# Third mixing stage: the gate product from rounded high and low parts, with the second stage's order changed

## The chip, the cores and the metric

The kernel runs on one core of one Trainium2 chip. The metric is the device time of one execution in microseconds (us), as the median over runs. The engines are PE (TensorE), with its weight loads listed apart as PEld; DVE (VectorE); ACT (ScalarE); POOL (GpSimd); and SP (SyncE), which issues most DMAs.

## The reference

The reference is a stack on a 256 x 1024 activation in float32: a feed-forward block (swiglu), a first mixing stage (two kinds of attention), a second feed-forward block, a second mixing stage (`ab_mixer`: a gated linear recurrence and stick-breaking attention), a third feed-forward block, a third mixing stage (`cd_mixer`: a state-space branch and block attention), a fourth feed-forward block and a final norm. The two places that matter here:

```
second:  h = associative_scan(a, b)                 # recurrence, 512 channels
         y_rg = h * gelu(gate)
         w = exp(log_sigmoid(z) + later)            # stick-breaking weights
         y_sb = w @ v
         out = concat([y_rg, y_sb]) @ w_out
third:   y = gelu(s5 state output + d_skip * u)
         y_s5 = y * sigmoid(y @ glu_w + glu_b)      # the gate product: 256 x 512 by 512 x 512
         out = concat([y_s5, attention]) @ w_out
```

The state output is computed group by group in the reference; its gelu `y` and the gate product `y @ glu_w` are the part that the change rewrites.

## The kernel before, in words

All activations stay on the chip. Weights come in 1 MB items (128 x 2048 floats) into two slots of `gu_raw`, issued by SP one after the other; SP issues item g when item g - 2 is split. Each item is split before use: ACT writes a rounded high part (`gu_high`, type fp32r, L1199) and DVE the difference, the low part (`gu_low`, L1848). Activations are split in the same way. A matrix product then is three passes over the pairs of parts, `PASSES` = high by high, high by low, low by high (L334), each at fp32r. A few small products are done in plain f32 instead; the gate product `glu_out` (L1111) is one of them, 16 matmuls of 128 x 128 by 128 x 256.

Every engine has its own program, in an order written out by hand; engines wait for each other by counting semaphores, and an engine works through its own queue strictly in order.

**Second mixing stage** (PE L1011 to L1044, ACT L1695 to L1761, DVE L2386 to L2464). PE runs ten projections (units 0 to 9) into PSUM, with the products of the stick-breaking branch in between: `stick_scores`, `stick_sums` (L968, into the banks `STICK_R`), `stick_values` (L985). Then come eight output units `out_unit(1, j, t, ...)` (L801): four weight items j by two halves t of the rows, 12 matmuls each, into banks `2t + q`. The units j = 0 and 1 read the recurrence's four channels (semaphore `rg_done`), j = 2 and 3 the stick-breaking heads (`sbo_done`). ACT does the exponentials (`stick_exp`, `stick_log`, `stick_weights`), the high parts (`stick_part`, the copies into `oT[0]`, `stick_high`), the evacuation of units 8 and 9 and the high parts of the weights (`next_high`). DVE does the softplus, the low parts (`stick_low`, `low_of`), the exponents (`stick_exponent`), the recurrence's scan and its product with the gate (`rg_y`), and the low parts of the weights (`next_low`).

**Third mixing stage** (PE L1127 to L1160, ACT L1781 to L1828, DVE L2547 to L2573). After the last projection PE runs scores of four heads (`head_scores`), the state products of four chunks (`s5_states`, L1098), the transposes of the probabilities (`head_transposes`), the values (`head_values`) and then `glu_out`. DVE finds the row maxima with the bias (`head_max`, L2109 and L2114), normalises the probabilities (`head_normal`, L2120 and L2124), adds the states to the skip term (`s5_sum`, L2517, which reads PSUM), and splits weights and outputs. ACT does the exponentials, evacuates transposes (`head_pT_out`), applies gelu in place on `yT` (`s5_gelu`, L1806) and the sigmoid (L1819). The gate weights `glu` lie in SBUF since the third feed-forward block. POOL's last instruction in this stage is a subtraction (L2770) at 814 us; what follows in its queue is the final norm.

`hT_both` holds the split input of the projections (4096 floats a partition). It is read until the last projection and written again at the next norm. `oT` are the split outputs, laid over the `dn` buffers: chunks 0 to 3 for the recurrence or the state branch, 4 to 7 for the heads.

The helper on which both stages' low parts rest:

```
def low_of(c, src, name, value, done, dst=hT):
    dve.wait_ge(s[name], value)
    nc.vector.tensor_tensor(dst[1][:, c, :], src, dst[0][:, c, :], ALU.subtract) \
      .then_inc(s[done], 1)
```

Of the kernel before, what the change touches and what calls it, by code (L numbers as in the profile page):

```python
# [29 lines left out]
ACT = mybir.ActivationFunctionType  # L30
ALU = mybir.AluOpType
AX = mybir.AxisListType

P = 128
SEQ = 256
# [39 lines left out]
MIX_IN = (9, 10, 8)  # L75
# [7 lines left out]
HEADS = 4  # L83
# [50 lines left out]
UNITS = [sum(MIX_IN[:m]) + MIX_OUT * m for m in range(4)]  # L134
# [16 lines left out]
def build(nc, a):  # L151
    with ExitStack() as ctx:
# [33 lines left out]
        def bank(i, n=1):  # L186
            return ps[:, i * 512:(i + n) * 512]
# [104 lines left out]
        def in_time(v):  # L292
# [23 lines left out]
            "y_gelu", "glu_psum", "glu_sig", "s5_y", "s5_high", "s5_done",  # L316
# [111 lines left out]
        def s5_rows(c, q):  # L428


            first = 32 * ((q + c // 2 * 2) % 4)
            return slice(first, first + 32)

# [93 lines left out]
        def _(pe):  # L527
# [503 lines left out]
            project(1, 9, False, (1,))  # L1031
            stick_values(0)
            stick_values(1)
            wait_unit(pe, 1, 9)
            out_unit(1, 0, 0, range(4), mixed)
            stick_values(2)
            stick_values(3)
            out_unit(1, 0, 1, range(4), mixed)
# [72 lines left out]
            def glu_out():  # L1111

                pe.wait_ge(s["y_sum"], 4)
                for o in range(4):
                    for k in range(4):
                        if o == 0:
                            pe.wait_ge(s["y_gelu"], k + 1)
                        i = nc.tensor.matmul(bank(6 + o // 2)[:, o % 2 * SEQ:(o % 2 + 1) * SEQ],
                                             glu[:, k, o * P:(o + 1) * P], yT[:, k, :], start=k == 0, stop=k == 3)
                    if o % 2:  # L1120
                        i.then_inc(s["glu_psum"], 1)
# [43 lines left out]
        def _(act):  # L1165
# [377 lines left out]
            def next_high(v):  # L1543

                gu_high(MIX_ITEM[0] + v + 2)
# [138 lines left out]
            def stick_weights(b):  # L1684

                act.wait_ge(s["t_ready"], b + 1)
                nc.scalar.activation(zs[:, b, :, :], zs[:, b, :, :], ACT.Exp).then_inc(s["w_ready"], 1)
# [48 lines left out]
            step.done(act)  # L1736
            for b in range(2, 4):
                stick_log(b)
            next_high(7)
# [8 lines left out]
            for b in range(2):  # L1748
                stick_weights(b)
            act.wait_ge(s["r_psum"], 4)  # L1750
            for c in range(4):
                act.wait_ge(s["rg_y"], c + 1)
                nc.scalar.activation(oT[0][:, c, :], xc[:, c, :], ACT.Copy).then_inc(s["rg_high"], 1)
            evacuate(1, 9, vS[:, :, SEQ:2 * SEQ])
# [48 lines left out]
            def s5_gelu(c):  # L1803

                act.wait_ge(s["y_sum"], c + 1)
                nc.scalar.activation(yT[:, c, :], yT[:, c, :], ACT.Gelu_apprx_tanh).then_inc(s["y_gelu"], 1)  # L1806

# [34 lines left out]
        def _(dve):  # L1842
# [382 lines left out]
            def next_low(v):  # L2225

                gu_low(MIX_ITEM[0] + v + 2)
# [213 lines left out]
            evacuate(1, 7, gg[:, 2:4, :])  # L2441
            for b in range(2, 4):
                stick_softplus(b)
            next_low(7)
# [10 lines left out]
            for b in range(2, 4):  # L2455
                stick_exponent(b)
            dve.wait_ge(s["rg_y"], 4)
            for c in range(4):
                low_of(c, xc[:, c, :], "rg_high", c + 1, "rg_done", oT)
            next_low(9)  # L2460
# [89 lines left out]
            for m in range(HEADS):  # L2550
                head_normal(m)
            for c in range(4):
                if c % 2 == 0:
                    dve.wait_ge(s["y_done"], c + 2)
                s5_sum(c)
# [35 lines left out]
        def _(pool):  # L2591
# [178 lines left out]
            nc.gpsimd.tensor_tensor(s5P3, s5P3, s5P4, ALU.subtract).then_inc(s["s5_sub"], 1)  # L2770
            pool.wait_ge(s["gpost_final"], 16)
# [144 lines left out]
```

## Time and profile before

| | |
|---|---|
| median of 3 runs | 1081.05 us (1080.99 to 1083.29) |
| the profiled execution's own time | 1080.78 us |
| its span in the profile | 1079.0 us |
| PE busy | 1062.5 us, 98% |
| DVE, ACT, POOL busy | 794.7 us (74%), 592.7 us (55%), 217.2 us (20%) |
| second mixing stage, until its last output unit | about 496 to 595 us |
| third mixing stage, until its last output unit | about 783 to 886 us |

The profiled execution's time is 1.8 us above its span; that is what lies around the span. Times in the rows below count from the start of the span. In a timeline a line is a run of instructions of one source line; in square brackets stands how long the engine was idle before it and what released it. The chain is followed back from the last instruction of the program: at each step to what released it, or to the instruction before it on the same engine.

### The profile page before, as it was taken

The numbers are of one execution on the slowest core, as the hardware profiler recorded it, in microseconds if no ns is written. First come the engines' busy times: TensorE is split into PE (matmuls) and PEld (weight loads), VectorE is DVE, ScalarE is ACT, GpSimd is POOL, SyncE is SP. The second block draws the span as 40 slices with busy tenths as digits, with TensorE's granted clock in tenths as the row PEclk, the third lists the DMA queues.
The fourth block names the chain that finished last, engine by engine and source line by source line (L and its number), as shares of the span: only waits on it lengthen the run. The fifth ranks groups of instructions, "written<-read, shape, count | busy, mean of one in ns | idle before, by whom it ended". The sixth has DMA issues, their size and how long they took to land.

```text
span 1079.0 us, 18756 instructions
## 1 busy us (share of the span) xinstructions
PE 1062.5 (98%) x7012; PEld 935.4 (87%) x7012; DVE 794.7 (74%) x1098; ACT 592.7 (55%) x857; POOL 217.2 (20%) x225
## 2 busy tenths in 40 slices
PE   9999999999999999999999999999999999999997
PEld 8888889888788888898998988888899889888886
DVE  5867776897678888766795788777558657777674
ACT  6546444767766445455796644454442765544453
POOL 0006000031069997000000398000000000000001
PEclk9999999999999999999999999999999999999999
DMA  7865455342345646453344655654434235545541
GB/s 263 297 245 201 176 177 202 132 152 80 136 162 191 226 175 233 175 198 115 124 151 156 241 198 184 222 186 175 176 118 159 94 141 192 217 175 186 207 152 39
DMA packets 37025, 189.64 MB, mean 176 GB/s; under 512 B 3824, under 2 KB 4592, under 8 KB 22640
## 3 DMA queue, kind: packets, MB, share of 16 engines
q1 hardware_dynamic: 34528, 181.22, 46.7%
q10 hardware_dynamic: 2160, 6.70, 1.8%
q0 software_dynamic: 288, 1.05, 0.3%
q8 instruction: 33, 0.54, 0.2%
q14 instruction: 16, 0.13, 0.0%
HBM read 187.90 MB, written 1.05 MB: 175 GB/s over the span
## 4 chain that ended last, share of the span: by engine, by line
PE 87%; DVE 6%; ACT 4%; issue 2%; DMA 1%; SPq 0%; DVEq 0%; ACTq 0%
PE ps L577 23%; PE ps L648 19%; PE ps L582 12%; PE ps L689 8%; PE ps L813 6%; PE ps L589 6%; PE ps L609 2%; PE ps L711 1%; DMA gu_raw<-in_wgu 1%; PE ps L537 1%; PE ps L624 1%; PE ps L729 1%; PE ps L636 1%; DVE gu_low L1848 1%; PE ps L778 1%
## 5 line engine op out<-in xcount | busy, mean ns | idle before, releaser
L577 PE MATMUL ps<-hT,gu_high 128*128 128x512 f32 x1152 | 286.8, 391 | 0.0
L577 PEld LDWEIGHTS ps<-hT,gu_high 128*128 128x128 f32 x1152 | 211.5, 188 | 41.6 <-DVE gu_low L1983 0.4
L1983 DVE TENSOR_TENSOR gu_low<-gu_raw,gu_high 128x2048 fp32r<-128x2048 f32 x83 | 195.9, 2361 | 7.5 <-ACT gu_high L1324 4.4
L582 PEld LDWEIGHTS ps<-hT,gu_low 128*128 128x128 f32 x1152 | 157.2, 190 | 11.2
L1324 ACT ACTIVATE gu_high<-gu_raw 128x2048 fp32r<-128x2048 f32 x84 | 160.4, 1910 | 9.3 <-PE ps L589 8.2
L582 PE MATMUL ps<-hT,gu_low 128*128 128x256 f32 x1152 | 160.6, 282 | 0.0
L1300 ACT ACTIVATE ffn_s<-ffn_s 128x256 f32<-128x256 f32 x88 | 36.8, 418 | 180.2 <-DVE ffn_s L1950 144.2
L1987 DVE TENSOR_TENSOR dn_low<-dn_raw,dn_high 128x1024 fp32r<-128x1024 f32 x84 | 112.2, 1336 | 2.7 <-ACT dn_high L1332 2.7
L1965 DVE TENSOR_TENSOR ffn_s<-ps,ffn_s 128x256 f32<-128x256 f32 x72 | 30.6, 424 | 109.0 <-ACT ffn_s L1312 109.0
L1199 ACT ACTIVATE gu_high<-gu_raw 128x2048 fp32r<-128x2048 f32 x37 | 70.8, 1914 | 71.0 <-PE ps L689 41.9
L1332 ACT ACTIVATE dn_high<-dn_raw 128x1024 fp32r<-128x1024 f32 x84 | 88.7, 1056 | 35.8 <-PE ps L648 35.8
L1848 DVE TENSOR_TENSOR gu_low<-gu_raw,gu_high 128x2048 fp32r<-128x2048 f32 x35 | 81.1, 2317 | 31.2 <-ACT gu_high L1199 31.2
L648 PE MATMUL ps<-dn_high,act_high 128*128 128x512 f32 x320 | 100.2, 394 | 1.2 <-DVE act_low L1975 0.9
L648 PE MATMUL ps<-dn_low,act_high 128*128 128x512 f32 x320 | 99.1, 391 | 0.0
L648 PE MATMUL ps<-dn_high,act_low 128*128 128x512 f32 x320 | 98.8, 390 | 0.0
L648 PEld LDWEIGHTS ps<-dn_low,act_high 128*128 128x128 f32 x320 | 60.1, 188 | 13.4
L648 PEld LDWEIGHTS ps<-dn_high,act_low 128*128 128x128 f32 x320 | 60.1, 188 | 13.1
L689 PE MATMUL ps<-hT,gu_high 128*128 128x256 f32 x384 | 70.3, 285 | 0.0
L589 PE MATMUL ps<-hT,gu_high 128*128 128x256 f32 x384 | 70.1, 284 | 0.0
L1306 ACT ACTIVATE ffn_s<-ps 128x256 f32<-128x256 f32 x72 | 27.3, 380 | 76.8 <-PE ps L582 76.7
L648 PEld LDWEIGHTS ps<-dn_high,act_high 128*128 128x128 f32 x320 | 54.9, 190 | 9.0 <-issue 2.4
L589 PEld LDWEIGHTS ps<-hT,gu_high 128*128 128x128 f32 x384 | 60.3, 192 | 0.6
(337 smaller groups left out, 1867.0 us busy)
## 6 DMA issues: line engine op xcount, KB each, us to landing
gu_raw<-in_wgu SPq DMA_DIRECT2D x126, 1024.0 KB, 4.8
dn_raw<-in_wdn SPq DMA_DIRECT2D x88, 512.0 KB, 5.3
x<-in_x SPq DMA_DIRECT2D x2, 512.0 KB, 5.3
gu_raw<-in_wgu SPq DMA_DIRECT2D x2, 512.0 KB, 6.1
scratch<-in_glu ACTq DMA_DIRECT2D x1, 1024.0 KB, 9.3
scratch<-in_biasM ACTq DMA_DIRECT2D x1, 1024.0 KB, 4.9
s5in<-in_s5in ACTq DMA_DIRECT2D x1, 768.0 KB, 4.4
out_x<-scratch SPq DMA_DIRECT2D x3, 256.0 KB, 2.4
```

The source lines that it names most:

```text
L577: nc.tensor.matmul(out, gu[0][:, sl, o:o + P], hT_both[:, k, :, :].rearrange("p a s -> p (a s)"), start=k == 0, stop=False)
L582: i = nc.tensor.matmul(out[:, 0:SEQ], gu[1][:, sl, o:o + P], hT[0][:, k, :], start=False, stop=k == KC - 1)
L589: i = nc.tensor.matmul(out[:, 0:SEQ], gu[pw_][:, sl, o:o + P], hT[px][:, k, :], start=(pw_, px, k) == (0, 0, 0), stop=(pw_, px, k) == (1, ...
L648: i = nc.tensor.matmul(bank(2 * t + half), act_s[px][:, h, t * P:(t + 1) * P], dn[pw_][:, h, half * 512:half * 512 + 512], start=start and ...
L689: i = nc.tensor.matmul(unit_bank(v)[:, h * SEQ:(h + 1) * SEQ], lhsT, rhs, start=(pw_, px, k) == (0, 0, 0), stop=(pw_, px, k) == (1, 0, KC ...
L813: i = nc.tensor.matmul(out, oT[px][:, k, t * P:(t + 1) * P], both, start=(pw_, px, k) == (0, 0, own) and nth == 0, stop=(pw_, px, k) == (1 ...
L1199: nc.scalar.activation(gu[0][:, g % 2, :], gu_raw[:, g % 2, :], ACT.Copy) \
L1324: nc.scalar.activation(gu[0][:, sl, :], gu_raw[:, sl, :], ACT.Copy) \
L1332: nc.scalar.activation(dn[0][:, 1 - h, :], dn_raw[:, 1 - h, :], ACT.Copy) \
L1848: nc.vector.tensor_tensor(gu[1][:, g % 2, :], gu_raw[:, g % 2, :], gu[0][:, g % 2, :], ALU.subtract).then_inc(s["gu_split"], 1)
L1983: nc.vector.tensor_tensor(gu[1][:, sl, :], gu_raw[:, sl, :], gu[0][:, sl, :], ALU.subtract).then_inc(s["gu_split"], 1)
L1987: nc.vector.tensor_tensor(dn[1][:, 1 - h, :], dn_raw[:, 1 - h, :], dn[0][:, 1 - h, :], ALU.subtract) \
```

## The change

In the gate product the 16 plain f32 matmuls become 48 at fp32r, the three passes over high and low parts. The weights' parts are made by POOL: a copy of `glu` to `glu_r[0]` (type fp32r) and a subtraction to `glu_r[1]`, both over the two halves of `hT_both`, and so after the last projection. The gelu output's high part is an ACT copy right behind each gelu, its low part a `low_of` on DVE; both go to chunks 0 to 3 of `oT`. On DVE the first two `s5_sum` move between the second and the third `head_normal`.

In the second stage, PE's output unit (j, t) = (0, 0) moves ahead of all `stick_values`, and (0, 1) between the second and the third of them. On ACT `next_high(7)` moves ahead of the last `stick_log`, and the recurrence's high parts ahead of the first `stick_weights`. On DVE `next_low(7)` moves ahead of the last softplus, and the recurrence's low parts ahead of the last two exponents.

```diff
--- before.py
+++ after.py
@@ -313,7 +313,7 @@
             "gates_read", "z_psum", "z_evac", "z_log", "sp_sum", "sp_high", "sp_ready", "tri_ready", "r_psum", "t_ready",
             "w_ready", "sbo_psum", "sbo_high", "sbo_done",
             "bb_ready", "cc_ready", "bT_psum", "bT_ready", "lag_psum", "lag_ready", "bu_done", "s5_mod", "s5_sub", "s5_dem", "y_done", "y_sum",
-            "y_gelu", "glu_psum", "glu_sig", "s5_y", "s5_high", "s5_done",
+            "y_gelu", "y_high", "y_parts", "glu_high", "glu_split", "glu_psum", "glu_sig", "s5_y", "s5_high", "s5_done",
             "dve_step", "act_step", "pool_step"]}
         gu_loaded = [s["gu_loaded0"], s["gu_loaded1"]]
         dn_loaded = [s["dn_loaded0"], s["dn_loaded1"]]
@@ -430,6 +430,8 @@
 
             first = 32 * ((q + c // 2 * 2) % 4)
             return slice(first, first + 32)
+
+        glu_r = [hT_both[:, 4 * part:4 * part + 4, :, :].rearrange("p k a m -> p k (a m)") for part in range(2)]
 
         def head_bank(m):
 
@@ -1029,13 +1031,15 @@
             stick_sums(2)
             stick_sums(3)
             project(1, 9, False, (1,))
+            wait_unit(pe, 1, 8)
+            out_unit(1, 0, 0, range(4), mixed)
             stick_values(0)
             stick_values(1)
+            pe.wait_ge(s["t_ready"], 4)
+            out_unit(1, 0, 1, range(4), mixed)
             wait_unit(pe, 1, 9)
-            out_unit(1, 0, 0, range(4), mixed)
             stick_values(2)
             stick_values(3)
-            out_unit(1, 0, 1, range(4), mixed)
             for j in range(1, MIX_OUT):
                 for t in range(TT):
                     if (j, t) == (MIX_OUT - 1, 1):
@@ -1111,12 +1115,15 @@
             def glu_out():
 
                 pe.wait_ge(s["y_sum"], 4)
+                pe.wait_ge(s["glu_split"], 1)
                 for o in range(4):
                     for k in range(4):
                         if o == 0:
-                            pe.wait_ge(s["y_gelu"], k + 1)
-                        i = nc.tensor.matmul(bank(6 + o // 2)[:, o % 2 * SEQ:(o % 2 + 1) * SEQ],
-                                             glu[:, k, o * P:(o + 1) * P], yT[:, k, :], start=k == 0, stop=k == 3)
+                            pe.wait_ge(s["y_parts"], k + 1)
+                        for pw_, px in PASSES:
+                            i = nc.tensor.matmul(bank(6 + o // 2)[:, o % 2 * SEQ:(o % 2 + 1) * SEQ],
+                                                 glu_r[pw_][:, k, o * P:(o + 1) * P], oT[px][:, k, :],
+                                                 start=(pw_, px, k) == (0, 0, 0), stop=(pw_, px, k) == (1, 0, 3))
                     if o % 2:
                         i.then_inc(s["glu_psum"], 1)
 
@@ -1734,9 +1741,9 @@
             for b in range(2, 4):
                 stick_exp(b)
             step.done(act)
+            next_high(7)
             for b in range(2, 4):
                 stick_log(b)
-            next_high(7)
             for b in range(2, 4):
                 stick_part(b)
             next_high(8)
@@ -1745,12 +1752,12 @@
                 gv = gg[:, 2 * v:2 * v + 2, :]
                 nc.scalar.activation(gv, gv, ACT.Gelu_apprx_tanh).then_inc(s["gelu_done"], 1)
             evacuate(1, 8, vS[:, :, 0:SEQ])
-            for b in range(2):
-                stick_weights(b)
             act.wait_ge(s["r_psum"], 4)
             for c in range(4):
                 act.wait_ge(s["rg_y"], c + 1)
                 nc.scalar.activation(oT[0][:, c, :], xc[:, c, :], ACT.Copy).then_inc(s["rg_high"], 1)
+            for b in range(2):
+                stick_weights(b)
             evacuate(1, 9, vS[:, :, SEQ:2 * SEQ])
             for b in range(2, 4):
                 stick_weights(b)
@@ -1804,6 +1811,8 @@
 
                 act.wait_ge(s["y_sum"], c + 1)
                 nc.scalar.activation(yT[:, c, :], yT[:, c, :], ACT.Gelu_apprx_tanh).then_inc(s["y_gelu"], 1)
+                act.wait_ge(s["y_gelu"], c + 1)
+                nc.scalar.activation(oT[0][:, c, :], yT[:, c, :], ACT.Copy).then_inc(s["y_high"], 1)
 
             for m in range(2):
                 head_pT_out(m)
@@ -2439,9 +2448,9 @@
                 step.mark(nc.vector.tensor_tensor_scan(xc[:, c, :], rga[:, c, :], rgate[:, c, :], 0.0,
                                                        ALU.mult, ALU.add))
             evacuate(1, 7, gg[:, 2:4, :])
+            next_low(7)
             for b in range(2, 4):
                 stick_softplus(b)
-            next_low(7)
             for b in range(2, 4):
                 stick_low(b)
             for b in range(2):
@@ -2452,11 +2461,11 @@
             for c in range(4):
                 nc.vector.tensor_tensor(xc[:, c, :], xc[:, c, :], gg[:, c, :], ALU.mult) \
                   .then_inc(s["rg_y"], 1)
-            for b in range(2, 4):
-                stick_exponent(b)
             dve.wait_ge(s["rg_y"], 4)
             for c in range(4):
                 low_of(c, xc[:, c, :], "rg_high", c + 1, "rg_done", oT)
+            for b in range(2, 4):
+                stick_exponent(b)
             next_low(9)
             for b in range(4):
                 low_of(4 + b, bank(STICK_OUT[b])[:, 0:SEQ], "sbo_high", b + 1, "sbo_done", oT)
@@ -2547,12 +2556,18 @@
             evacuate(2, 6, kM[:, 2:4, :])
             for m in range(HEADS):
                 head_max(m)
-            for m in range(HEADS):
-                head_normal(m)
+            head_normal(0)
+            head_normal(1)
+            dve.wait_ge(s["y_done"], 2)
+            s5_sum(0)
+            s5_sum(1)
+            head_normal(2)
+            head_normal(3)
+            dve.wait_ge(s["y_done"], 4)
+            s5_sum(2)
+            s5_sum(3)
             for c in range(4):
-                if c % 2 == 0:
-                    dve.wait_ge(s["y_done"], c + 2)
-                s5_sum(c)
+                low_of(c, yT[:, c, :], "y_high", c + 1, "y_parts", oT)
             next_low2(6)
             for m in range(2):
                 low_of(4 + m, head_bank(m), "o_high", PAIRS + m + 1, "o_ready", oT)
@@ -2768,6 +2783,11 @@
             nc.gpsimd.memset(s5s["t"], 0.0).then_inc(s["cc_ready"], 1)
             pool.wait_ge(s["s5_mod"], 2)
             nc.gpsimd.tensor_tensor(s5P3, s5P3, s5P4, ALU.subtract).then_inc(s["s5_sub"], 1)
+            pool.wait_ge(s["cd_loaded"], 32)
+            pool.wait_ge(s["proj_done"], UNITS[2] + MIX_IN[2])
+            nc.gpsimd.tensor_copy(glu_r[0], glu).then_inc(s["glu_high"], 1)
+            pool.wait_ge(s["glu_high"], 1)
+            nc.gpsimd.tensor_tensor(glu_r[1], glu, glu_r[0], ALU.subtract).then_inc(s["glu_split"], 1)
             pool.wait_ge(s["gpost_final"], 16)
             for k in (0, 2):
                 wait_x(pool, 6, k)
```

## Rows read from the trace of the kernel before

**Rows 1.** The page: busy time by engine; the chain that ended last, by engine.

```profile
PE 1062.5 (98%) x7012; PEld 935.4 (87%) x7012; DVE 794.7 (74%) x1098; ACT 592.7 (55%) x857; POOL 217.2 (20%) x225
...
PE 87%; DVE 6%; ACT 4%; issue 2%; DMA 1%; SPq 0%; DVEq 0%; ACTq 0%
```

**Rows 2.** Chain of waits, third stage: start us, us, what.

```profile
842.06 2.87 PE ps L689 x24
...
847.95 0.62 DVE scratch L2124 x2
...
854.94 6.91 PE ps L1118 x32
```

**Rows 3.** Timeline, third stage, PE's weight loads: start us, us, engine, line, instruction.

```profile
848.62 0.42 PEld L839 LDWEIGHTS ps<-ident,scratch 128*128 128x128 f32 x4 [0.23 <-DVE scratch L2124]
...
852.07 0.73 PEld L852 LDWEIGHTS ps<-ffn_s,scratch 128*128 128x128 f32 x4
...
854.67 1.38 PEld L1118 LDWEIGHTS ps<-scratch 128*128 128x128 f32 x7
```

**Rows 4.** Timeline, second stage, PE's weight loads, ACT, DVE; last row the chain's.

```profile
560.36 0.30 PEld L689 LDWEIGHTS ps<-gu_high,hT 128*128 128x128 f32 x2 [0.49 <-DVE gu_low L1848]
...
570.84 0.19 PEld L813 LDWEIGHTS ps<-gu_high,dn_high 128*128 128x128 f32 x1 [0.93 <-ACT scratch L1362]
...
572.15 1.91 ACT L1199 ACTIVATE gu_high<-gu_raw 128x2048 fp32r<-128x2048 f32 x1
...
574.09 2.29 DVE L1848 TENSOR_TENSOR gu_low<-gu_raw,gu_high 128x2048 fp32r<-128x2048 f32 x1 [3.41 <-ACT gu_high L1199]
...
575.37 16.55 PE ps L813 x72
```

**Rows 5.** Timeline, third stage, ACT: evacuation of the last projection; the last gelu.

```profile
844.97 0.84 ACT L1362 ACTIVATE scratch<-ps,small 128x256 f32<-128x256 f32 x2 [0.46 <-PE ps L689]
...
854.23 0.42 ACT L1806 ACTIVATE scratch<-scratch 128x256 f32<-128x256 f32 x1 [0.59 <-DVE scratch L2517]
```

**Rows 6.** Timeline, third stage, DVE: the last two sums; two low parts.

```profile
852.21 1.99 DVE L2517 SCALAR_TENSOR_TENSOR scratch<-scratch,cols,ps 64x256 f32<-64x256 f32 x4 [0.69 <-PE ps L1105]
...
856.43 0.75 DVE L1872 TENSOR_TENSOR dn_low<-ps,dn_high 128x256 fp32r<-128x256 f32 x2
```

**Rows 7.** POOL's groups by form: line, operation, shapes, count, busy us, mean ns.

```profile
L2770 POOL TENSOR_TENSOR chw<-chw,scratch 128x1024 f32<-128x1024 f32 x1 | 2.4, 2406 | 142.2 <-DVE scratch L2525 142.2
...
L2681 POOL TENSOR_SCALAR scratch<-scratch 128x1024 f32<-128x1024 f32 x1 | 1.1, 1097 | 0.1
...
L2742 POOL CAST act_high<-scratch 128x256 fp32r<-128x256 f32 x1 | 0.4, 396 | 0.0
```

**Rows 8.** Timeline, feed-forward blocks, POOL and DVE side by side.

```profile
330.76 0.29 DVE L1973 CAST act_high<-ffn_s 128x256 fp32r<-128x256 f32 x1
331.10 0.42 DVE L1975 TENSOR_TENSOR act_low<-ffn_s,act_high 128x256 fp32r<-128x256 f32 x1
...
340.64 2.40 POOL L2596 TENSOR_TENSOR scratch<-scratch,chw 128x1024 f32<-128x1024 f32 x1
340.74 2.58 DVE L1975 TENSOR_TENSOR act_low<-ffn_s,act_high 128x256 fp32r<-128x256 f32 x1
...
637.81 0.81 POOL L2596 TENSOR_TENSOR chw<-chw,small 128x256 f32<-128x256 f32 x1
638.18 0.59 DVE L1973 CAST act_high<-ffn_s 128x256 fp32r<-128x256 f32 x1
```

**Rows 9.** Timeline, first mixing stage, POOL beside DVE's maxima.

```profile
261.04 0.42 DVE L2243 CUSTOM_DVE_ANT_0 scratch<-ps,scratch 128x256 f32<-128x256 f32 x1 [0.58 <-PE ps L765]
...
261.17 1.43 POOL L2651 TENSOR_TENSOR scratch<-scratch 128x256 f32<-128x256 f32 x2 [11.63 <-ACT scratch L1479]
```

**Rows 10.** Stretches at the end: us, PE, PEld, DVE, ACT, POOL busy, granted clock, DMA.

```profile
1069.00:1074.20 5.20, 2.56 (x12) 1.79 (x10) 3.49 (x7) 3.18 (x8) 3.74 (x3) 1.00 0.00 0
1074.40:1079.00 4.60, 0.00 (x0) 0.00 (x0) 0.60 (x1) 0.64 (x1) 0.60 (x1) 0.71 0.61 228
```

## The prediction

> **What bounds the kernel now.** I read the page first, then the chain of waits in the two mixing stages that the change touches, then the timelines of single engines there. On the page PE is busy 98% of the span and 87% of the chain that ended last is PE [rows 1]. So an edit pays only by shortening PE's own work or one of its few waits, and costs whatever new wait it puts in front of PE.
>
> In the third mixing stage the chain leaves PE and runs on VectorE (DVE), through `head_max` and `head_normal` (L2124) to the transposes; then it is PE up to the gate product (L1118) [rows 2]. The gate product is 32 records in 6.91 us, 0.216 us each, two for each of its 16 matmuls. PE's weight loads show how tight the handover is: the transposes start 0.23 us after they could, released by `head_normal`, and the next group, values and transposes, starts at 852.07 and runs without a gap into the gate product at 854.67 [rows 3]. Here VectorE has no slack.
>
> In the second mixing stage PE waits 0.49 us for the split of the last projection's weights, 0.93 us for ScalarE's evacuation of that projection, and then runs 72 products of the output units from 575.37 on, 0.23 us each. The weights of the next output unit are cast at 572.15 and their low part is there at 576.38 [rows 4].
>
> About 0.2% (2.2 us) is what a measurement of this kernel can tell from no change.
>
> **The change, part by part.**
>
> Second stage. Unit 9's split moves ahead of the softplus, so the 0.49 us wait goes; but softplus, low parts and exponents come 0.1 us later, so the last sums wait for an exponent and 0.4 us of the gain are left. The output unit moves ahead of the values: it no longer waits for the evacuation but for the recurrence's low parts, which VectorE now writes before the last two exponents. ScalarE casts those high parts before its exponentials and waits some 0.4 us for VectorE's products there, so its queue to the next output unit's weights is 1.0 us later: cast until 575.05 instead of 574.07, low part until 577.35 instead of 576.38. PE is through the first output unit and the values at about 576.0 and waits for those weights until 577.4. Before, it came to them 12 products after 575.37, at 578.1 [rows 4]. Gain 0.6 us (0.7 rounded down, since each step carries a hop between engines); between 1.4 (both waits gone, nothing late) and a loss of 0.5 (ScalarE's queue later than I count). What is late next is that split. DMA issues keep their places relative to the splits, and no queue of SP or POOL is passed here.
>
> Gate product. Instead of 32 records at 0.216 us there are 48 products of the kind that takes 2.87 us for 24, 0.1196 each [rows 2]: 5.74 us, so PE's work falls by 1.2 us. But the product needs its left side split and its right side split first.
>
> Right side. ScalarE adds four copies behind the four gelus, VectorE four subtracts. A gelu takes 0.42 [rows 5], and I price the copy like it; a low part takes 0.375 (0.75 for two) [rows 6]. The sums of the first two chunks move ahead, so only the last two matter. They end at 854.2 in the trace [rows 6]; gelu 3 and its copy give about 855.2, the fourth low part about 855.75. PE waits for it with three quarters of the first output block done and has 39 products left: 855.75 + 39 x 0.1196 = 860.4. The old product gave way to the next loads at 861.5 (854.67 + 32 x 0.2135). Gain 1.0 if nothing else is late. The weight split of the first output unit, which now comes behind the low parts, ends at 858.2 and is wanted after 862: it costs nothing. On ScalarE the copies push back the evacuations for heads 2 and 3 and the cast of the second output unit's weights by some 1.6 us; those weights are wanted 24 products (5.4 us) after the first unit's, past 867, and have that room.
>
> Left side. GpSimd (POOL) copies the 128x2048 weights and subtracts. It must wait for all projections, because it writes over hT; ScalarE waits for the same event and starts at 844.97 [rows 5]. The trace has no copy of that size. Bounds: twice the cheap 128x1024 scalar form, 2.2 us, and eight times the 128x256 cast, 3.2 us; I take 2.4, nearer the larger form. The subtract is twice the 128x1024 tensor_tensor of 2.41: 4.8 us [rows 7]. So POOL copies until 847.4 and subtracts from 847.5 to 852.3. Taken by itself this hides: PE wants the product at 854.7. If that cover were gone, each us past 855.7 would cost one. Behind it in POOL's queue stands only the final norm.
>
> It is not by itself, though. When POOL runs a two-input instruction, VectorE's instructions with two SBUF inputs wait to its end: the low part of 0.42 us became 2.58 when POOL's 128x1024 instruction started 0.10 us ahead of it. The 128x256 cast of 0.29, with one SBUF input, became 0.59 behind one of 0.81 [rows 8]. VectorE's fused bias-and-maximum, which reads PSUM, ran its 0.42 us beside POOL undisturbed [rows 9]. `head_normal`'s passes over probabilities (L2124) read one SBUF tensor, and two of 128x256 take 0.62 [rows 2]: 0.31 each, the cast's rate, so I count them with the cast. The first is due at 847.95, inside the subtract. It waits until 852.3, and about 0.15 more if the tiny scalings behind the maxima wait too: 4.5 us late.
>
> Then the stage follows with PE in order. First transposes at 853.1 instead of 848.62 (PE idle since 848.4); from there to the last state products, which end before 852.07, it was 3.4 us, so they end at 856.5 [rows 3]. The last two sums, 2.0 us [rows 6], run 856.7 to 858.7, the fourth low part ends at 860.2. PE's values and transposes (2.6 us) are done by 859.1 and do not count. Gate product: 860.25 + 39 x 0.1196 = 864.9 against 861.5. That is a loss of 3.4 us, 4.4 of it the wait. All PE work behind it follows almost without gaps, so it stays in the time.
>
> On POOL against VectorE the rows give the whole wait. The Trainium skill (GPSIMD Engine Reference, Key points) speaks only of contention between the two on SBUF; read as sharing in turns, it would give a smaller loss, which is the third rival.
>
> Sum: -0.6 + 3.4 = +2.8 us on the profiled execution of 1080.78, whose span is 1079.0. The median is 0.27 above it: 1081.05 + 2.8 = **1083.9**. Its own range is 1083.0 to 1085.2: from a stage-two gain of 1.4 to one of nothing, and a copy of up to 3.2.
>
> **The rivals.**
>
> 1. The split hides (not slower). The place is POOL's subtract against `head_normal`; it decides whether L2124 waits for it at all. If one-tensor passes with a per-row factor get through, PE's transposes stay at 848.6, both gains stand, -1.0 - 0.6 = -1.6: 1079.5. For it: no row shows L2124's own form beside POOL, and POOL is idle all through this stage now. Against it: its rate equals the cast's, and the cast waits. Even then four low parts with two SBUF inputs come at 854, when POOL should be done. It turns to a loss once the wait passes 1.6 us.
>
> 2. The wait and the clock. PE would sit idle 4.7 us. The granted clock of the last 4.6 us of the trace, in which PE runs nothing, is 0.71, a mix of the two levels 2.4 and 1.2 GHz; in the 5.2 us before, which hold the last 2.6 us of matmuls, it is 1.00 [rows 10]. So an idle of about this length can lose it. Behind the idle stand 2.5 us of transposes and state products on the path, which at half rate take 2.5 more: 1083.9 + 2.5 = 1086.4. Against it: the end row does not say at which moment it fell, and the 2.6 us of idle ahead of that stretch lost nothing. The Trainium skill (TensorE: Matmul & The Clock Gate, Part 1) says that an idle array goes back to half rate; the end row agrees.
>
> 3. Shared by turns. POOL and VectorE both run, each slower: eight passes of 0.31 doubled, about 1.3 us of it ahead of the last state products. -1.6 + 1.3 = -0.3: 1080.8. Against it: the 2.58 row, where the small instruction got nothing until the long one ended.
>
> **How the numbers follow.** Forecast 0.50, clock rival 0.17, hidden split 0.20, shared turns 0.13. The range needs the first two and the larger part of the others: it reaches from the centre of the hidden split, 1079.4, to nearly the clock case, 1086.2, and leaves out about half of the one and half of the other, some 0.18. Faster by over 0.2% is below 1078.9: a quarter of the hidden split, 0.06 with what shared turns add. Slower is above 1083.2: four fifths of the forecast (0.40) and the clock case (0.17), 0.57. Within 0.2%: 0.37.
>
> **What would show it.** Right: on POOL two instructions from about 845 to 852; VectorE's L2124 group with one instruction of some 4 us (or a small one in front of it); PE's weight loads of the head transposes with an idle of over 4 us ahead; the gate product 48 records in about 5.7 us, with a short wait for its low parts; the output unit of stage two ahead of the values and a wait of about 1.4 us for the next unit's weights. Wrong: L2124 at its 0.62 for two while POOL's subtract runs; a POOL subtract well under 4.8 us; a granted clock below 1.00 behind the idle (rival 2); or PE waiting at the gate product for POOL's split itself, which I count as ready.

## The result, and the profile after

The changed kernel takes 1085.34 us (median of 10 runs) beside 1082.14 us of the kernel before (10 runs, taken in turn with it). The ratio is 1.0029, with a 95% interval of [1.0020, 1.0037]: slower, by 2.2 to 4.0 us. One of the ten executions took 1754 us at a mean granted clock of 0.556; the ratio is that of the other nine, whose median is 1085.15 us. The profiled execution took 1085.15 us (span 1083.3 us), 4.4 us more than the execution that the prediction was worked on.

The page of the changed kernel, the lines that answer to [rows 1]:

```profile
PE 1063.3 (98%) x7028; PEld 937.2 (87%) x7028; DVE 800.0 (74%) x1102; ACT 594.6 (55%) x861; POOL 225.0 (21%) x227
...
PE 84%; DVE 8%; ACT 4%; issue 2%; DMA 1%; SPq 0%; DVEq 0%; ACTq 0%
```

DVE has 2 points more of the chain and PE 3 fewer. PE is busy 0.8 us longer, though the gate product got shorter; the clock below explains that. The chain of waits of the third stage (start us, us, what) shows the place where DVE came in:

```profile
847.41 3.90 DVE stat L2123
...
851.41 0.63 DVE scratch L2133 x2
...
852.08 1.97 PE ps L841 x8
854.05 3.52 PE ps L1109 x128
...
860.46 5.76 PE ps L1124 x48
```

The step of 3.90 us is L2123, the last line of `head_max`: it multiplies two numbers per partition by -1. Before it was 0.17 us, on another line number (timeline of DVE in the kernel before):

```profile
847.68 0.17 DVE L2114 TENSOR_SCALAR stat<-stat 128x2 f32<-128x2 f32 x1
```

The timelines of POOL and of DVE in the changed kernel (start us, us, engine, line, instruction) show what it waits for:

```profile
844.79 1.89 POOL L2788 CAST hT<-scratch 128x2048 fp32r<-128x2048 f32 x1 [28.49 <-PE ps L691]
846.76 4.53 POOL L2790 TENSOR_TENSOR hT<-scratch,hT 128x2048 fp32r<-128x2048 f32 x1
```

```profile
846.48 0.22 DVE L2123 TENSOR_SCALAR stat<-stat 128x2 f32<-128x2 f32 x1
846.62 0.41 DVE L2118 CUSTOM_DVE_ANT_0 bb<-ps,scratch 128x256 f32<-128x256 f32 x1
...
846.96 0.41 DVE L2118 CUSTOM_DVE_ANT_0 bb<-ps,scratch 128x256 f32<-128x256 f32 x1
...
847.41 3.90 DVE L2123 TENSOR_SCALAR stat<-stat 128x2 f32<-128x2 f32 x1
851.22 0.15 DVE L2129 RECIPROCAL stat<-stat 128x2 f32<-128x2 f32 x1
851.41 0.61 DVE L2133 TENSOR_SCALAR scratch<-scratch,stat 128x256 f32<-128x256 f32 x2
```

POOL's subtract ends at 846.76 + 4.53 = 851.29, the scaling at 847.41 + 3.90 = 851.31. Ahead of it the fused maxima (L2118), which read PSUM and one SBUF tensor, run beside POOL at their 0.41 us, the one at 846.96 wholly beside the subtract. The passes over the probabilities (L2133) come after the subtract and take their usual 0.61 for two.

PE's weight loads, which answer to [rows 3], and PE beside the granted clock (stretch, us, busy us of PE, PEld, DVE, ACT, POOL, granted clock, DMA):

```profile
852.08 1.57 PEld L841 LDWEIGHTS ps<-ident,scratch 128*128 128x128 f32 x8 [3.96 <-DVE scratch L2133]
```

```profile
848.00:850.00 2.00, 0.28 (x21) 0.12 (x9) 2.00 (x1) 0.00 (x0) 2.00 (x1) 1.00 0.00 0
850.00:852.00 2.00, 0.00 (x0) 0.00 (x0) 1.96 (x5) 0.65 (x3) 1.28 (x1) 0.72 0.00 0
852.00:854.00 2.00, 1.92 (x11) 1.58 (x12) 1.93 (x9) 1.04 (x3) 0.00 (x0) 0.50 0.00 0
854.00:856.00 2.00, 2.00 (x81) 2.00 (x84) 0.95 (x5) 1.88 (x3) 0.00 (x0) 0.50 0.03 8
856.00:858.00 2.00, 2.00 (x62) 1.80 (x55) 0.36 (x1) 1.55 (x4) 0.00 (x0) 0.57 0.00 0
858.00:860.00 2.00, 2.00 (x14) 1.72 (x13) 1.91 (x6) 1.18 (x3) 0.00 (x0) 1.00 0.00 0
```

PE is idle for 3.96 us (0.23 in [rows 3]). While it is idle the clock falls to half (0.72 in the stretch from 850), and PE does the transposes and the second state products at 1.2 GHz: the clock is full again only in the stretch that begins at 858. The gate product itself, 48 records in 5.76 us on the chain, runs at full clock and waits for nothing.

In the second stage PE's two larger waits of [rows 4], 0.49 and 0.93 us, are gone. What is left of waits there (PE's weight loads):

```profile
571.76 0.20 PEld L995 LDWEIGHTS ps<-scratch 128*64 128x64 f32 x4 [0.35 <-ACT scratch L1694]
...
577.98 0.19 PEld L815 LDWEIGHTS ps<-gu_high,dn_high 128*128 128x128 f32 x1 [0.44 <-DVE gu_low L1857]
```

By its position the stage gained about 0.85 us: ACT's table load ahead of its last exponentials stands at 551.00 (before: 550.20), so the trace was 0.80 us late there, and the transposes of x in the last output unit start at 591.49 (before: 591.53).

For the third stage one measure serves all runs below: **the stretch** from the second group of head scores to the transposes of x in the last output unit (the expectations call its start the last projection or the first value products). PE's weight loads at its two ends, in the kernel before and in the changed one:

```profile
844.65 1.60 PEld L827 LDWEIGHTS ps<-scratch 128*128 128x128 f32 x8
...
882.28 1.02 PEld L537 LDWEIGHTS ps<-ident,x 128*128 128x128 f32 x8
```

```profile
844.38 1.60 PEld L829 LDWEIGHTS ps<-scratch 128*128 128x128 f32 x8
...
886.64 1.02 PEld L539 LDWEIGHTS ps<-ident,x 128*128 128x128 f32 x8
```

The stretch is 37.63 us in the kernel before and 42.26 us in the changed one: +4.63. With the -0.27 us that the trace is ahead at its start this is all of the 4.4 us between the two profiled executions. The 3.2 us between the medians is less, since the execution before that was profiled lies 1.4 us below its later median.

### The profile page after: what moved, and what is told of

It is laid out like the page before. It is cut to its first block, busy times and chain, and to the rows that moved or that the text cites. A ratio compares the mean times of both kernels' runs of the same rounds, so it can differ in the third digit from the quotient of the medians.

```text
span 1083.3 us, 18799 instructions
## 1 busy us (share of the span) xinstructions
PE 1063.3 (98%) x7028; PEld 937.2 (87%) x7028; DVE 800.0 (74%) x1102; ACT 594.6 (55%) x861; POOL 225.0 (21%) x227
## 4 chain that ended last, share of the span: by engine, by line
PE 84%; DVE 8%; ACT 4%; issue 2%; DMA 1%; SPq 0%; DVEq 0%; ACTq 0%
PE ps L579 23%; PE ps L650 19%; PE ps L584 12%; PE ps L691 7%; PE ps L591 6%; PE ps L815 6%; PE ps L611 1%; DVE gu_low L1857 1%; DMA gu_raw<-in_wgu 1%; PE ps L713 1%; PE ps L626 1%; PE ps L539 1%; PE ps L731 1%; PE ps L638 1%; PE ps L780 1%
```

## The experiments

Theory after the result: one DVE instruction waits for the whole of POOL's subtract, PE idles and loses its clock behind it; without that the gate product would pay about 1 us. The rivals: the loss is in the new gate product or its low parts, the reordered stage adds to it, or the clock costs nothing. The first four kernels ran together beside 26 runs of the kernel before (median 1082.44).

**The second stage alone.** The kernel before with the new orders of PE, ACT and DVE in the second stage, nothing of the third.

```diff
+            wait_unit(pe, 1, 8)
+            out_unit(1, 0, 0, range(4), mixed)
             stick_values(0)
             stick_values(1)
+            pe.wait_ge(s["t_ready"], 4)
+            out_unit(1, 0, 1, range(4), mixed)
...
```

> Only the second stage's new order, third stage as before. Theory (the two halves are separate, the second stage gains 0.85 us, as the distance between the two traces changes there): 0.85 us faster than before, between 0.5 and 1.2, which is within what a measurement can tell; PE's wait ahead of the second output unit about 0.4 us, for the weights' split. Rival (the 0.85 is a drift between two executions): no difference, 0 within 0.3.

Measured: 1081.12 us, ratio 0.9992 [0.9983, 1.0001]. PE's wait for the next weights is 0.41 us at 577.93. ScalarE's table load stands at 550.95, 0.75 us behind the kernel before, and the transposes of x in the last output unit at 591.44, 0.09 us ahead of it. So the stage gains some 0.8 us by the trace and 1.3 by the median; the interval just includes no change. The trace does not look like a drift between two executions: with the old order (the next kernel) the distance to the kernel before stays, 0.32 us at the table load and 0.31 at the transposes.

**The third stage alone.** The changed kernel with the second stage's orders put back.

```diff
-            wait_unit(pe, 1, 8)
-            out_unit(1, 0, 0, range(4), mixed)
             stick_values(0)
             stick_values(1)
...
```

> Only the third stage's change, second stage as before. Theory: slower than before by what the whole change costs plus the 0.85 us that the second stage gave, 4.0 to 4.7 us; from the last projection to the last transposes 42.3 us as in the changed kernel, against 37.6. Rival (the second stage's order moved the third stage's timing): less than 3.5 us.

Measured: 1086.81 us, ratio 1.0044 [1.0031, 1.0058]. The stretch is 845.24 to 887.50 = 42.26 us, that of the changed kernel to the hundredth, with the same idle time of 3.96 us. All of the loss is in the third stage.

**The product without the split.** POOL's two instructions and PE's wait for them are taken out, so the weights' parts are not made.

```diff
-                pe.wait_ge(s["glu_split"], 1)
...
-            nc.gpsimd.tensor_copy(glu_r[0], glu).then_inc(s["glu_high"], 1)
-            pool.wait_ge(s["glu_high"], 1)
-            nc.gpsimd.tensor_tensor(glu_r[1], glu, glu_r[0], ALU.subtract).then_inc(s["glu_split"], 1)
```

> GpSimd's copy and subtract are left out, and PE's wait for them; the gate product reads whatever lies in hT as its weights, so that product is not the reference's. All 48 products, the four copies and the four low parts stay. Theory (GpSimd's subtract holds VectorE's scaling and with it the stage): the scaling takes 0.17 again, PE's idle at the head transposes is 0.2, the clock stays at 1.00, and the kernel is 1.5 to 2.2 us faster than before. Rival (the longer way from gelu to the product, copy and low part, is what costs): still slower than before by 1 us or more, and PE waits ahead of the gate product.

Measured: 1080.35 us, ratio 0.9976 [0.9966, 0.9985]. DVE and PE (timelines of this kernel):

```profile
848.17 0.17 DVE L2122 TENSOR_SCALAR stat<-stat 128x2 f32<-128x2 f32 x1
```

```profile
849.11 0.42 PEld L841 LDWEIGHTS ps<-ident,scratch 128*128 128x128 f32 x4 [0.23 <-DVE scratch L2132]
```

The scaling has its 0.17 us back, PE its 0.23 us of idle time, and the clock stays at 1.00. The stretch is 845.14 to 881.70 = 36.56 us. So the fp32r product with its copies, its low parts and the new order of the sums gains 37.63 - 36.56 = 1.07 us when nothing holds DVE, and the split alone costs 42.26 - 36.56 = 5.70 us.

**The clock.** Sixteen products that nobody reads fill PE's idle time in the changed kernel; the wait of DVE stays.

```diff
             s5_states(0)
             s5_states(1)
+            fill(16, 0)
             head_transposes(0)
```

> The whole change, with 16 small matmuls of the identity (0.234 us each, 3.7 us) on PE into an unused part of a bank, in the place where it now idles 4.0 us. Theory (the idle costs twice, once itself and once by the clock): the granted clock is 1.00 all through 840 to 870, the state products behind the wait take 2.05 us again instead of 3.35, and the kernel is 1.5 to 2.2 us faster than the changed kernel, so 1.0 to 1.7 us slower than before; VectorE's scaling still waits 3.9 us. Rival (the half clock lies beside other waits): time as the changed kernel's, 3.2 us slower than before.

Measured: 1083.42 us, ratio 1.0017 [1.0008, 1.0027]. PE's weight loads and two stretches with the granted clock (columns as above):

```profile
848.20 3.65 PEld L549 LDWEIGHTS ps<-ident 128*128 128x128 f32 x32
852.09 0.42 PEld L841 LDWEIGHTS ps<-ident,scratch 128*128 128x128 f32 x4 [0.24 <-DVE scratch L2134]
```

```profile
850.00:854.00 4.00, 3.88 (x71) 3.28 (x73) 3.89 (x12) 2.18 (x6) 1.29 (x1) 1.00 0.02 4
854.00:858.00 4.00, 4.00 (x116) 3.54 (x105) 3.43 (x11) 3.88 (x9) 0.00 (x0) 1.00 0.02 4
```

The transposes start at 852.09, no earlier than in the changed kernel, and the scaling takes 3.92 us; but the clock stays at 1.00, and the second 128 state products take 1.80 us, where at half clock they took 3.35. The stretch is 844.37 to 884.43 = 40.06 us. That splits the 5.70 us: the clock's part is 42.26 - 40.06 = 2.2 us, the wait's is 40.06 - 36.56 = 3.5 us.

The next three ran together, beside 21 runs of the kernel before (median 1082.25). They ask what exactly waits, and for how much.

**The subtract in eight pieces** of 128x256.

```diff
-            nc.gpsimd.tensor_tensor(glu_r[1], glu, glu_r[0], ALU.subtract).then_inc(s["glu_split"], 1)
+            for k in range(4):
+                for h in range(2):
+                    hs = slice(h * SEQ, (h + 1) * SEQ)
+                    i = nc.gpsimd.tensor_tensor(glu_r[1][:, k, hs], glu[:, k, hs], glu_r[0][:, k, hs], ALU.subtract)
+            i.then_inc(s["glu_split"], 1)
```

> GpSimd's subtract of the weights in eight pieces of 128x256 (4.53 us / 8, some 0.6 us each) instead of one of 128x2048; all else as in the changed kernel. Theory (VectorE's 128x2 scaling waits for the end of the one GpSimd instruction that runs, so the length of that instruction is the price): the scaling takes at most 0.6 to 0.8 us instead of 3.90, the passes after it lose at most a piece each, the idle time of TensorE ahead of the head transposes falls from 3.96 us to 0.5 to 2, the granted clock stays 1.00, the stretch from the first value products to the last transposes is 37 to 39 us (42.26 in the changed kernel, 36.56 without the split), and the kernel takes 1080.5 to 1082.5, 3 to 5 us less than the changed kernel. Rival (VectorE waits until GpSimd has no instruction left to run, however it is cut): the scaling again takes 3.9 us, the clock falls to half, and the time is 1085 to 1086.

Measured: 1082.27 us, ratio 0.9997 [0.9987, 1.0007]. POOL and DVE:

```profile
847.14 5.80 POOL L2793 TENSOR_TENSOR hT<-scratch,hT 128x256 fp32r<-128x256 f32 x8
```

```profile
847.79 0.17 DVE L2123 TENSOR_SCALAR stat<-stat 128x2 f32<-128x2 f32 x1
847.87 0.16 DVE L2129 RECIPROCAL stat<-stat 128x2 f32<-128x2 f32 x1
848.06 1.39 DVE L2133 TENSOR_SCALAR scratch<-scratch,stat 128x256 f32<-128x256 f32 x2
```

```profile
849.50 0.42 PEld L841 LDWEIGHTS ps<-ident,scratch 128*128 128x128 f32 x4 [1.01 <-DVE scratch L2133]
850.97 0.42 PEld L841 LDWEIGHTS ps<-ident,scratch 128*128 128x128 f32 x4 [1.04 <-DVE scratch L2133]
```

DVE now gets in between the pieces. The scaling has its 0.17 us; it starts only 0.08 us ahead of the end of a piece, so it shows little. The passes show the price: beside the pieces each takes 0.54 to 0.82 us instead of 0.35, a pair (the two overlap a little) 1.39 instead of 0.62. PE waits 1.01 and 1.04 us ahead of its transposes, and the granted clock is 1.00 in every stretch from 844 to 870. The stretch is 844.75 to 882.83 = 38.08 us, 4.2 less than in the changed kernel, as the theory had it. A DVE instruction waits for the POOL instruction that is running, not for POOL's whole work: that grew from 4.53 to 5.80 us.

**The split some 6 us earlier.** Its parts go to the `dn` buffers, which are free once the last feed-forward product is through; the third stage's output parts change places with it, and POOL waits for that product and for a late step of DVE on the state inputs (`s5_dem`).

```diff
-        glu_r = [hT_both[:, 4 * part:4 * part + 4, :, :].rearrange("p k a m -> p k (a m)") for part in range(2)]
+        glu_r = [d[:, :, :].rearrange("p a (b m) -> p (a b) m", m=512) for d in dn]
...
-            pool.wait_ge(s["proj_done"], UNITS[2] + MIX_IN[2])
+            pool.wait_ge(s["down_done"], 3 * FCH)
+            pool.wait_ge(s["s5_dem"], 2)
```

> The split of the gate weights is put some 6 us earlier, to where VectorE and TensorE have other work: its high and low parts go to a buffer of the feed-forward part that is free by then, and GpSimd waits for the last feed-forward product and the decay columns instead of the third stage's projections. Theory (what the split costs is its place beside the scaling): the copy and subtract take the same 1.9 and 4.5 us but end by about 845, the scaling at about 847 is 0.17 us again, TensorE's idle time ahead of the head transposes is 0.2 to 0.5 us, the clock stays 1.00, and the kernel takes 1080 to 1081 us, like the one without the split (1080.35) and 1.5 to 2.5 us less than the kernel before. Rival (the split makes another VectorE step late wherever it is put): an earlier scaling or exponent takes 4 to 5 us, the value products start late, and the time is 1082 to 1085.

Measured: 1080.35 us, ratio 0.9983 [0.9974, 0.9992]: 1.9 us less than the kernel before, and some 5 us less than the changed one. DVE and PE:

```profile
841.70 3.13 DVE L2132 TENSOR_SCALAR stat<-stat 128x2 f32<-128x2 f32 x1
844.75 0.41 DVE L2127 CUSTOM_DVE_ANT_0 scratch<-ps,scratch 128x256 f32<-128x256 f32 x1
...
847.41 0.17 DVE L2132 TENSOR_SCALAR stat<-stat 128x2 f32<-128x2 f32 x1
```

```profile
848.35 0.42 PEld L850 LDWEIGHTS ps<-ident,scratch 128*128 128x128 f32 x4 [0.42 <-DVE scratch L2142]
```

An earlier scaling waits here, 3.13 us, to the end of a subtract that runs from 840.22 to 844.81. PE is still in its projections then, and DVE had 2.68 us of idle time a little later, ahead of the maxima of the last two heads; the wait falls into it. At the transposes 0.42 - 0.23 = 0.19 us of it is left. The stretch is 844.20 to 880.97 = 36.77 us, 0.2 above the kernel without a split. The rival is half right, an earlier step does wait, but it costs almost nothing there.

**The subtract behind the maxima.** POOL additionally waits until the last maximum is scaled, so that only the passes lie beside the subtract.

```diff
             pool.wait_ge(s["glu_high"], 1)
+            pool.wait_ge(s["max_ready"], PAIRS + HEADS)
```

> GpSimd's subtract of the weights additionally waits until VectorE has scaled the last maximum, so that only the probability passes of VectorE lie beside it. Theory of the prediction (a probability pass waits for the whole subtract): the scaling takes 0.17 us, the subtract runs from about 847.3 to 851.9, the first probability pass takes 3 to 4.5 us instead of 0.6, the transposes start at 852 to 853.5 after an idle time of 3.5 to 5 us, the clock falls to half, and the kernel takes 1085 to 1087. Rival (only the small scaling waits, and a pass with its own accumulated sum runs beside the subtract): the passes take 0.6 us, the transposes start at about 849, the clock stays 1.00, and the time is 1080.3 to 1081.5.

Measured: 1086.68 us, ratio 1.0039 [1.0025, 1.0052]. POOL, DVE and PE:

```profile
849.61 4.51 POOL L2791 TENSOR_TENSOR hT<-scratch,hT 128x2048 fp32r<-128x2048 f32 x1 [1.05 <-DVE stat L2123]
```

```profile
849.30 0.17 DVE L2123 TENSOR_SCALAR stat<-stat 128x2 f32<-128x2 f32 x1
849.38 0.16 DVE L2129 RECIPROCAL stat<-stat 128x2 f32<-128x2 f32 x1
849.57 4.96 DVE L2133 TENSOR_SCALAR scratch<-scratch,stat 128x256 f32<-128x256 f32 x2
```

```profile
854.59 1.57 PEld L841 LDWEIGHTS ps<-ident,scratch 128*128 128x128 f32 x8 [4.58 <-DVE scratch L2133]
```

Now the scaling is free and the pair of passes takes 4.96 us. Taken singly, the first pass waited: it takes 4.70 us, from 849.57 to 854.27, and ends 0.15 us behind the subtract (849.61 to 854.12), although by its record it starts 0.04 us ahead of it; the second takes 0.34. PE idles 4.58 us and the clock falls to 0.50 again. A pass waits as a scaling does; the changed kernel's passes took no harm only because the scaling had waited in their place.

**Copies instead of the subtract.** Two more copies of the weights take the subtract's place. This ran later, beside 15 runs of the kernel before (1082.06).

```diff
-            nc.gpsimd.tensor_tensor(glu_r[1], glu, glu_r[0], ALU.subtract).then_inc(s["glu_split"], 1)
+            nc.gpsimd.tensor_copy(glu_r[1], glu).then_inc(s["glu_high"], 1)
+            pool.wait_ge(s["glu_high"], 2)
+            nc.gpsimd.tensor_copy(glu_r[1], glu).then_inc(s["glu_split"], 1)
```

> The subtract that makes the weights' low part is replaced by two more copies of the weights, so GpSimd works through three copies of 128x2048 (1.89 us each) in the same place; the gate product then adds the rounded weights twice and leaves the true low part out. GpSimd is busy from about 845 to 851, as long as before within a microsecond, but with instructions of one input alone. Theory (VectorE's scaling and its passes wait only for a GpSimd instruction with two inputs; the copy in the changed kernel left a scaling at 0.22 us): the scaling takes 0.2 us and the passes 0.6 to 0.8 us for two, the transposes start at about 849 with under 1 us of idle time, the clock stays 1.00, and the kernel takes 1080.2 to 1081.5. Rival (any long GpSimd instruction holds them, and the copy's 0.22 us was chance of its place): the scaling or a pass takes 1 to 3 us, the transposes start at 850.5 to 852, and the kernel takes 1082 to 1085.

Measured: 1084.09 us, ratio 1.0015 [1.0006, 1.0024]. POOL and DVE:

```profile
848.61 1.91 POOL L2790 CAST hT<-scratch 128x2048 fp32r<-128x2048 f32 x1
850.58 1.90 POOL L2792 CAST hT<-scratch 128x2048 fp32r<-128x2048 f32 x1
```

```profile
849.28 1.26 DVE L2123 TENSOR_SCALAR stat<-stat 128x2 f32<-128x2 f32 x1
850.44 0.15 DVE L2129 RECIPROCAL stat<-stat 128x2 f32<-128x2 f32 x1
850.63 2.24 DVE L2133 TENSOR_SCALAR scratch<-scratch,stat 128x256 f32<-128x256 f32 x2
```

PE's weight loads, and two stretches with the granted clock:

```profile
852.92 0.43 PEld L841 LDWEIGHTS ps<-ident,scratch 128*128 128x128 f32 x4 [2.95 <-DVE scratch L2133]
```

```profile
852.00:854.00 2.00, 1.00 (x7) 0.78 (x8) 1.97 (x7) 0.38 (x1) 0.47 (x1) 0.99 0.00 0
854.00:856.00 2.00, 2.00 (x63) 1.67 (x65) 1.76 (x7) 1.67 (x3) 0.00 (x0) 0.50 0.03 8
```

My theory fell and the rival held. The scaling ends at 850.54, two hundredths behind a copy's end (850.52), and the next pass again waits for the copy behind it (it takes 1.99 us, to 852.61; that copy ends at 852.47). A POOL instruction with one input holds DVE like one with two. The scaling of 0.22 us at 846.48 in the changed kernel, which I had read as running free beside the copy, ends at 846.70 where the copy ends at 846.68: it too had waited, for 0.05 us. Here PE's idle time was 2.95 us, and the clock still fell, when PE had been at work again for about 1 us: 0.99 from 852 to 854, 0.50 from 854 to 856.

## Why the prediction was right, point by point

The time, 1085.3 us, lies in the range (1079.4 to 1086.2), slower was the likeliest of the three, and the difference, +3.2 us between medians, is near the forecast's +2.8. By the nine runs of the ratio it is +3.0. But two of its terms were off, one rival's price was paid, and the two misses have opposite signs: that the sum came so near is in part luck. The time lies at the edge of the forecast's own range (1083.0 to 1085.2); what holds it safely is the wider one, which was drawn to take in most of the clock rival.

**Second stage: right, a little low.** Forecast 0.6 us of gain, measured some 0.85. The two waits went, and what is late next is the weights' low part, as forecast. The 1.4 us of waiting for it are 0.44. Counted from the table load (0.80 us later in this trace), PE comes there 0.7 us later than forecast and the low part is there a little earlier. Two small waits of 0.35 us each, at 571.76 and at 576.21, make up the 0.7, but the second, which nothing in the profile releases, has its like in the kernel before (573.80); so what made PE late there is not shown.

**Gate product: right.** 48 x 0.1196 = 5.74 was forecast and 5.76 measured; a gain of 1.0 "if nothing else is late", and 1.07 in the kernel without the split.

**The mechanism on the left side: right in kind, with another instruction in front.** The forecast had POOL's subtract hold the passes of `head_normal`, and the tiny scalings only as an addition of 0.15 us. It was the scaling that waited, and the forecast's own times say so: its subtract starts at 847.5, the last scaling stood at 847.68 in the trace before. That the copy took 1.89 us, below my lower bound of 2.2 (I took 2.4), only made the overlap longer. That the passes wait as well was right: the kernel with the subtract behind the maxima shows it. PE's idle time, forecast at 4.7 us, was 3.96: the copy was 0.5 us shorter than I took it and the subtract 0.3 (4.53 against 4.8).

**The step that failed is "from there to the last state products it was 3.4 us".** I carried that duration over from a trace at full clock. From the first transposes (852.08) to the end of the last state products (857.33) it took 5.25 us, at half clock; with the fills, at full clock, the same piece takes 3.11 (852.09 to 855.20). So the third stage's loss, forecast at 3.4, was 4.63. By the runs it is -1.07 for the product (forecast -1.0), +3.5 for the wait (forecast +4.4) and +2.2 for the clock (forecast nothing): the wait was put 0.9 too high and the clock 2.2 too low.

**The rivals.** "The wait and the clock", given 0.17, is what happened in kind: its 2.5 us for the clock measured 2.2. Its time of 1086.4 was 1.1 us too high, mostly since the wait was shorter than the forecast's; as a difference, +5.3 against +3.2, it was 2.1 too high, for the kernel before was slower in these runs (1082.14) than in the three of the prediction (1081.05). I held against it that 2.6 us of idle ahead of the last stretch of [rows 10] lost nothing; 2.95 us lost it in the kernel with copies, while 1.01 and 1.04 us with work in between did not in the one with pieces. "The split hides" would have been right had the split stood 6 us earlier (36.77 us against 36.56). "Shared by turns" has no run for it with one long subtract; only pieces bring turns about, by cutting the instruction.

The Trainium skill (SBUF — State Buffer, "Who interferes with whom") says that whichever of the two engines issues first holds the shared ports for its whole instruction while the other blocks fully, that `tensor_scalar` on VectorE can run in a mode which needs those ports, that outside such a mode an instruction with at most one SBUF input does not contend, and that the order of issue decides who blocks. The traces here fit the first three: `tensor_scalar` instructions of 3.90, 4.70 and 1.26 us, each ending 0.02 to 0.15 us behind a POOL instruction, and the maxima at 0.41 beside it. On the order they are not clear: the pass of 4.70 us starts, by its record, 0.04 us ahead of the subtract for which it waits. That the ports are the reason no run here shows; the runs show the waits. The skill speaks against the third rival more clearly than the rows did.

## What to carry to other kernels

When work is put on GpSimd because it is idle, ask which VectorE instructions lie beside it, the smallest ones too: the price is up to the length of one GpSimd instruction, paid by the next VectorE instruction of a kind that waits (here `tensor_scalar` on SBUF alone, not the maxima from PSUM), and paid again if GpSimd has started another by then (behind two copies of 1.9 us PE lost 2.95). It counts where PE is waiting for that VectorE instruction. Move the work to a stretch where VectorE has slack (here worth some 5 us against the changed kernel), or cut it into pieces short enough for the chain to bear the wait for one (some 3 us). And when an edit leaves PE idle, as here for 2.95 and 3.96 us, price the work behind the wait at half clock too.

## What was not expected of the hardware

- A VectorE instruction on 128x2 numbers, 0.17 us by itself, took 3.90 us: how small it is does not help it.
- GpSimd's copy with one input holds VectorE as its subtract does (1.26 us for the 128x2 scaling beside a copy of 1.91).
- The clock's fall cost 2.2 us on top of 3.96 us of idle time. The granted clock was 0.50 in the stretches from 852 and 854 and 0.57 in that from 856, though PE had been at work again since 852.08.
- How long PE had been idle does not tell by itself when the clock falls. In the changed kernel PE's last product ends at 848.28 and the clock falls in the stretch from 850; in the kernel with copies PE's last product ends at 850.14 and the clock falls only at about 854, after PE had taken up work again at 852.92; at the end of the kernel before, PE's last product ends at 1071.56 and the clock is 1.00 until 1076 and 0.66 from there to 1077. So PE had been idle longer behind the row of 0.71 in [rows 10] than the 4.6 us that the clock rival read from it.
- GpSimd copied 128x2048 floats to fp32r in 1.89 us, less than twice the 1.10 us of its 128x1024 scalar form [rows 7]; the subtract of that size took 4.53 us, a little under twice the 2.41 us of the 128x1024 one.
